# Alternating up-projection quarters with down-projection tiles, and weighting the mixers' shares of dense work, in a hybrid encoder on one core

**Profile.** One profiled execution on the slowest core, in us unless ns is written; L12 is line 12 of the kernel. 1 busy time (PEld: TensorE's weight loads), 2 busy tenths in 40 slices (PEclk: granted clock), 3 DMA queues, 4 the chain that ended last, 5 costly groups with the idle time before them and its releaser, 6 DMA issues. The chain is left out here.

```text
span 3157.0 us, 40532 instructions
## 1 busy us (share of the span) xinstructions
PE 2884.0 (91%) x16272; PEld 2360.8 (75%) x16272; DVE 1888.6 (60%) x3051; ACT 1342.6 (43%) x2131; POOL 0.2 (0%) x4
## 2 busy tenths in 40 slices
PE   5988879789899999989899999999989998999998
PEld 5967768678677778978676677887867777777787
DVE  4743755455666666655566767564656576566665
ACT  3331545345434554246533444325563354343332
POOL 0000000000000000000000000000000000000000
PEclk9987889889999999999999999999989999999999
DMA  3311101101121112211121111231111121232222
GB/s 121 111 40 42 41 27 34 54 34 61 62 73 67 67 67 100 105 67 55 46 74 67 61 67 67 74 111 54 54 61 67 61 73 55 80 107 87 100 94 80
DMA packets 64231, 218.55 MB, mean 69 GB/s; under 512 B 7342, under 2 KB 9006, under 8 KB 64046
## 3 DMA queue, kind: packets, MB, share of 16 engines
q1 hardware_dynamic: 64046, 215.98, 19.2%
HBM read 211.76 MB, written 4.19 MB: 68 GB/s over the span
## 5 line engine op out<-in xcount | busy, mean ns | idle before, releaser
L498 PE MATMUL ps<-hh,wlo 128*128 128x512 f32 x1696 | 694.0, 409 | 20.3 <-DVE hl L1403 11.1
L500 PE MATMUL ps<-hh,whi 128*128 128x512 f32 x1696 | 675.8, 398 | 0.0
L499 PE MATMUL ps<-hl,whi 128*128 128x512 f32 x1696 | 675.0, 398 | 0.0
L1355 DVE TENSOR_TENSOR wlo<-raw,whi 128x1024 fp32r<-128x1024 f32 x388 | 472.8, 1219 | 87.6 <-ACT whi L947 86.8
L947 ACT ACTIVATE whi<-raw 128x1024 fp32r<-128x1024 f32 x388 | 404.2, 1051 | 104.4 <-DMA raw<-d_w_units 104.0
L498 PEld LDWEIGHTS ps<-hh,wlo 128*128 128x128 f32 x1696 | 324.4, 191 | 99.3 <-issue 18.2
L500 PEld LDWEIGHTS ps<-hh,whi 128*128 128x128 f32 x1696 | 323.9, 191 | 73.3
L499 PEld LDWEIGHTS ps<-hl,whi 128*128 128x128 f32 x1696 | 324.5, 191 | 66.0
L498 PE MATMUL ps<-acth,wlo 128*128 128x512 f32 x704 | 301.8, 429 | 57.7 <-DVE x L1543 44.7
L1543 DVE TENSOR_TENSOR x<-x,ps 128x512 f32<-128x512 f32 x352 | 239.8, 683 | 160.2 <-PE ps L500 157.7
L499 PE MATMUL ps<-actl,whi 128*128 128x512 f32 x704 | 286.5, 407 | 0.0
(11 more groups left out here) (264 smaller groups left out, 4055.5 us busy)
## 6 DMA issues: line engine op xcount, KB each, us to landing
raw<-d_w_ffn SPq DMA_DIRECT2D x264, 512.0 KB, 3.2
raw<-d_w_units SPq DMA_DIRECT2D x124, 512.0 KB, 3.3
x<-d_x_in SPq DMA_DIRECT2D x24, 256.0 KB, 6.5
d_x_out<-x SPq DMA_DIRECT2D x16, 256.0 KB, 3.1
ropec<-d_rope SPq DMA_DIRECT2D x3, 128.0 KB, 4.1
ropes<-d_rope SPq DMA_DIRECT2D x3, 128.0 KB, 3.9
cmask<-d_chunkmask SPq DMA_DIRECT2D x1, 256.0 KB
w2s<-d_w2p SPq DMA_DIRECT2D x1, 256.0 KB
```

Source lines behind the costliest of these rows:

```text
L498: pe.matmul(out, stat[1], mov[0], start=first, stop=False)
L499: pe.matmul(out, stat[0], mov[1], start=False, stop=False)
L500: return pe.matmul(out, stat[0], mov[0], start=False, stop=last)
L1355: dve.tensor_tensor(wlo[:, SLOT[u], :, :], raw[:, SLOT[u], :].rearrange("p (k c) -> p k c", k=KT), whi[:, SLOT[u], :, :].bitcast(F32), ALU ...
```

**Timings so far.**

| what | value |
|---|---|
| time, median of 3 (lowest to highest) | 3155.12 us (3153.72 to 3170.22) |
| profiled execution: its own time, span | 3158.78 us, 3157.0 us |
| mean granted TensorE clock | 0.956 |
| TensorE (PE) busy | 2884.0 us, 91% |
| VectorE (DVE) busy | 1888.6 us, 60% |
| ScalarE (ACT) busy | 1342.6 us, 43% |
| DMA | 218.55 MB, mean 69 GB/s |

**Computes.**

```python
def encoder_layer(x, ...):                       # x: 1 x 512 x 1024
    h = rms_norm(x, norm_mix_g)
    proj = h @ w_in
    aq, ak, av, bq, bk, bv, bg, ba, cq, ck, cv, co, cg = jnp.split(proj, offsets, axis=-1)
    attn = axial_gqa_attention(aq, ak, av, ...)  # 8 heads of 64, 2 key/value heads
    gla = gla_mixer(bq, bk, bv, bg, ba, ...)     # gated linear attention, both directions, 4 heads
    mls = mlstm_mixer(cq, ck, cv, co, cg, ...)   # mLSTM, both directions, 4 heads
    x = x + concatenate([attn, gla, mls]) @ w_out
    u = centred_dwconv(rms_norm(x, norm_ffn_g) @ w_up, conv_w, conv_b)   # 2 x 2816 columns
    gate, val = jnp.split(u, 2, axis=-1)
    return x + (jax.nn.silu(gate) * val) @ w_down
```

**Patch.** In the feed-forward, slots 8 to 23 of a round used to be eight down tiles and then the eight quarters of the second up tile; now down tiles stand in the even slots and those quarters in the odd ones. VectorE's additions, the two parts of the activation, the gate steps and the weight splits move to other slots with it; the high part of the first tile's activation moves from slot 16 to slot 23, since it overwrites what the down tiles read. The split of the weights moves from every fourth slot to the slots of `SPLIT_AT`. The weight slots are handed out by the time at which a unit's last reader ends, instead of by order of use. `weave` spreads the mixers' steps by weights for each kind of stage instead of evenly: the summed weights of a pass are stretched over 276 of 288 slots of the feed-forward (184 of 188 steps of the projection for pass 0).

The unit table's other stages, the like lines of the other engines and the calls of passes 1 to 3 are left out.

```diff
-M_STEPS = 149
-M_OVER = 276
-PRELUDE, LEAD = 2, 5
+PRELUDE = 2
+
+ATT_PACE = ((5, 4.0), (34, 1.0))
+GLA_PACE = ((5, 4.0),) + ((9, 3.0), (16, 1.7)) * 2 + ((4, 2.0),)
+LSTM_PACE = ((10, 2.0), (32, 2.0), (4, 3.0))
+MIX_PACE = ((5, 2.0),)
+
+
+def pace(n):
+
+    stages = (GLA_PACE, LSTM_PACE, ATT_PACE, MIX_PACE) if n == 0 else (ATT_PACE, GLA_PACE, LSTM_PACE, MIX_PACE)
+    weights = [w for stage in stages for count, w in stage for _ in range(count)]
+    return [sum(weights[:i]) / sum(weights) for i in range(len(weights))]
+
 
...
+    def take(kind, n, i, end, width=1):
+
+        slot = min(range(NR - width + 1), key=lambda r: (max(free[r:r + width]), r))
+        for o in range(width):
+            free[slot + o] = clock[0] + end
+            units.append((kind, n, i + o))
+            slots.append(slot + o)
+
...
+    def feed_forward(n):
+        first_unit["F", n] = len(units)
+        for i, kind, j in FFN_UNITS:
+            take("F", n, i, 24 * (j // 2) + (((4, 8), (16, 24))[j % 2][kind] if kind < 2 else 47))
+        clock[0] += F_SLOTS
+
...
+SPLIT_AT = {2: 2, 4: 3, 6: 4, 10: 5, 13: 6, 20: 7}
+
+
+def split_unit(p, q):
+
+    if q not in SPLIT_AT:
+        return None
     if p == 0:
-        return {0: 0, 1: 1, 4: 2, 5: 3}.get(q)
-    base = 4 + 6 * (p - 1)
+        return SPLIT_AT[q] - 2 if q >= 6 else None
     if p == NP:
-        return {2: base, 3: base + 1}.get(q)
-    return base + q
-
-
-def weave(dense, slots, mixer, over, lead=()):
+        return N_FFN + SPLIT_AT[q] - 6 if q >= 13 else None
+    return 4 + 6 * (p - 1) + SPLIT_AT[q]
+
+
+def weave(dense, slots, mixer, shares, over):
 
 
     done = 0
     for k in range(slots):
         next(dense)
-        if k < len(lead):
-            until = sum(lead[:k + 1])
-        else:
-            until = sum(lead) + (k + 1 - len(lead)) * (M_STEPS - sum(lead)) // (over - len(lead))
-        while mixer is not None and done < min(M_STEPS, until):
+        while done < len(shares) and shares[done] * over < k + 1:
             next(mixer)
             done += 1
-    while mixer is not None and done < M_STEPS:
+    while done < len(shares):
         next(mixer)
         done += 1
     for gen in (dense, mixer):
-        if gen is not None:
-            assert next(gen, None) is None
+        assert next(gen, None) is None
 
 
...
                     for q in range(24):
                         if p == 0 and q < 8:
                             continue
-                        if 8 <= q < 16:
+                        if q >= 8 and q % 2 == 0:
                             if p >= 1:
-                                down_tile(p - 1, q - 8)
+                                down_tile(p - 1, (q - 8) // 2)
                         elif p < NP:
-                            up_quarter(q // 4 % 2, 2 * p + q // 16, q % 4)
+                            r = q if q < 8 else (q - 9) // 2
+                            up_quarter(r // 4, 2 * p + q // 8 - q // 16, r % 4)
                         yield
 
...
-            weave(in_projection(1), P_STEPS, mixers(0), P_STEPS - 4)
+            weave(in_projection(1), P_STEPS, mixers(0), pace(0), P_STEPS - 4)
             out_projection(0)
-            weave(ffn(0), PRELUDE + F_SLOTS, mixers(1), M_OVER, (LEAD,) * PRELUDE)
+            weave(ffn(0), PRELUDE + F_SLOTS, mixers(1), pace(1), F_SLOTS - 12)
...
-                        if q % 4 == 1 and slot_unit(p, q // 4) is not None:
-                            split_hi(base + slot_unit(p, q // 4) + 2)
+                        if split_unit(p, q) is not None:
+                            split_hi(base + split_unit(p, q))
                         if p >= 1 and q == 0:
                             value_start(2 * p - 1)
-                        elif p >= 1 and q == 2:
+                        elif p >= 1 and q == 3:
                             act_high(2 * p - 1)
-                        elif p < NP and q in (8 if p == 0 else 4, 20):
+                        elif p < NP and q in (8 if p == 0 else 4, 16):
                             gate_start(2 * p + q // 16)
-                        elif p < NP and q in (9 if p == 0 else 6, 22):
+                        elif p < NP and q in (9 if p == 0 else 6, 18):
                             gate(2 * p + q // 16)
                         elif p < NP and q == (10 if p == 0 else 8):
                             value_start(2 * p)
-                        elif p < NP and q == 16:
+                        elif p < NP and q == 23:
                             act_high(2 * p)
...
-                        if p >= 1 and 9 <= q <= 16:
-                            add_down(p - 1, q - 9)
-                        if q % 4 == 2 and slot_unit(p, q // 4) is not None:
-                            split_lo(base + slot_unit(p, q // 4) + 2)
-                        if p >= 1 and q == 1:
+                        if p >= 1 and q >= 9 and q % 2:
+                            add_down(p - 1, (q - 9) // 2)
+                        if q and split_unit(p, q - 1) is not None:
+                            split_lo(base + split_unit(p, q - 1))
+                        if p >= 1 and q == 0:
+                            act_low(2 * p - 2)
+                        elif p >= 1 and q == 1:
                             conv(accv, 1, 4, 2 * p - 1, v_init, v_half, v_conv)
                         elif p >= 1 and q == 2:
                             product(2 * p - 1)
-                        elif p >= 1 and q == 3:
+                        elif p >= 1 and q == 4:
                             act_low(2 * p - 1)
-                        elif p < NP and q in (8 if p == 0 else 5, 21):
+                        elif p < NP and q in (8 if p == 0 else 5, 17):
                             conv(accg, 0, 0, 2 * p + q // 16, g_init, g_half, g_conv)
                         elif p < NP and q == (10 if p == 0 else 9):
                             conv(accv, 1, 4, 2 * p, v_init, v_half, v_conv)
                         elif p < NP and q == 11:
                             product(2 * p)
-                        elif p < NP and q == 17:
-                            act_low(2 * p)
```

More of the change, by code:

```diff
@@ L92 @@
 F_SLOTS = 24 * (NP + 1)
-M_STEPS = 149
-M_OVER = 276
-PRELUDE, LEAD = 2, 5
-NR = 5
[L100 to L135, removed]
+PRELUDE = 2
[7 more added lines that the diff above has]
+    return [sum(weights[:i]) / sum(weights) for i in range(len(weights))]
+NR = 5
 def ffn_index(kind, j):
@@ L148, with unit_table, projection, output @@
 assert [i for i, _, _ in FFN_UNITS] == list(range(N_FFN))
-def slot_unit(p, q):
+def unit_table():
+    units, slots = [], []
+    first_unit = {}
+    clock = [0]
+    free = [-NR + r for r in range(NR)]
+    def take(kind, n, i, end, width=1):
[4 more added lines that the diff above has]
+            slots.append(slot + o)
+    def projection(n):
+        first_unit["P", n] = len(units)
+        for m, (kind, _) in enumerate(P_ITEMS):
+            take("P", n, FIRST_UNIT[m], 2 * (FIRST_UNIT[m] + 2 - kind), 2 - kind)
+        clock[0] += P_SLOTS
+    def output(n):
+        first_unit["O", n] = len(units)
+        for i in range(N_OUT):
+            take("O", n, i, 4 * (i + 1))
+        clock[0] += 4 * N_OUT
+    def feed_forward(n):
[3 more added lines that the diff above has]
+        clock[0] += F_SLOTS
+    projection(0)
+    projection(1)
+    output(0)
+    for n in range(1, NI):
+        if n >= NSEQ:
+            projection(n)
+        feed_forward(n - 1)
+        output(n)
+    feed_forward(NI - 1)
+    return units, slots, first_unit
+UNITS, SLOT, FIRST = unit_table()
+N_UNITS = len(UNITS)
+EARLIER = [max((v for v in range(u) if SLOT[v] == SLOT[u]), default=None) for u in range(N_UNITS)]
+NTH = [sum(SLOT[v] == SLOT[u] for v in range(u + 1)) for u in range(N_UNITS)]
+SPLIT_AT = {2: 2, 4: 3, 6: 4, 10: 5, 13: 6, 20: 7}
+def split_unit(p, q):
+    if q not in SPLIT_AT:
+        return None
     if p == 0:
-        return {0: 0, 1: 1, 4: 2, 5: 3}.get(q)
-    base = 4 + 6 * (p - 1)
+        return SPLIT_AT[q] - 2 if q >= 6 else None
     if p == NP:
-        return {2: base, 3: base + 1}.get(q)
-    return base + q
-def weave(dense, slots, mixer, over, lead=()):
+        return N_FFN + SPLIT_AT[q] - 6 if q >= 13 else None
+    return 4 + 6 * (p - 1) + SPLIT_AT[q]
+def weave(dense, slots, mixer, shares, over):
     done = 0
@@ L924, in _ @@
                 alone(in_projection(n))
-                weave(ffn(n - 1), F_SLOTS, mixers(n), M_OVER)
+                weave(ffn(n - 1), F_SLOTS, mixers(n), pace(n), F_SLOTS - 12)
                 out_projection(n)
```

**Estimate beforehand.** TensorE was taken to bound the kernel where dense work runs alone, and to wait in its in-order stream in the woven stages; 3155 - 35 - 25 + 12 = about 3107 us, 3040 to 3165 us in 8 of 10 cases.

**Outcome.** The edit saved 2.3% of the run time.

The changed kernel takes 3086.8 us (3081.94 to 3090.38, four executions) against 3157.97 us of the kernel before beside it: a ratio of 0.9773, 95% interval 0.9748 to 0.9797, about 71 us less. The profiled execution took 3088.26 us; this is its page.

The account below looks back on a forecast made before the run.

Parts of the forecast that it names:

- The down tiles: Feed-forward down tiles' waits for VectorE's additions, 44.7 us: three slots of slack, about 4.2 us, instead of one take off 35 us.
- The key transposes: Gated mixer's state-key steps get 2.8 slots instead of 1.85; their two waits, 22.2 and 14.0 us, lose about 25 us.
- Attention with half its dense work: Attention steps fall from 1.85 slots to 0.93, about 1.3 us; their two waits, 12.6 and 7.5 us, grow by 12 us.
- The rival: Roughly 130 attention steps each wait 0.7 us more: 90 us in against 60 out, about 3185 us; slower given 0.16.
- mLSTM keeps its 36.4 us: mLSTM steps in the woven stages keep 1.86 slots each, so their 36.4 us of waits stay.
- There the new order has no idle time to win.: Dense work alone, 2800 to 2900 us: TensorE busy 99.72 of 100 us with 427 matmuls, so nothing to gain.

**Why the prediction was right, and where its sizes were off.**

The forecast was 48 us less, 3107 us, inside 3040 to 3165 us; 71 us less was measured. **The main cause: TensorE waited in its own stream for VectorE in the woven stages, at the down tiles and at the gated mixer's key transposes, and the change put other matmuls into both places.** With the new order of slots alone the kernel took 3124.5 us, with the new shares alone 3136.0 us, with both 3086.8 us. The two waits fell from 44.7 to 2.3 us and from 36.2 to 12.1 us, 66 us together, but other waits grew, and TensorE's idle time fell by 46 us, from 273 to 227 us. That is close to the 48 us of the forecast, in part by luck: it took 60 us off and added 12, where 66 went and 20 came back, most of it in waits that it did not name. The other 25 us are a shorter busy time of the same matmuls, which the forecast put at nothing.

*The down tiles, 35 us taken off for a slack of three slots instead of one.* The size fits the new order alone, about 35 us, but not term by term: there these waits fell by 39.2 us, idle time by 22.8 us and busy time by 15.3 us. The reason given was only a part. With the changed kernel set back to one slot of slack (all rounds but the last, which has no up quarters) the kernel took 3103.7 us, 17 us more, not the 35 to 49 us that the order is worth; the three woven feed-forwards took 29.4 us more, and pass 0, where nothing was changed, 14.7 us less. In the last feed-forward, which runs alone, one slot cost nothing (381.0 against 380.6 us, 386.1 us in the old order). So something besides the slack helps. The order also moved VectorE's additions from eight slots in a row to every second one and shifted splits and activation steps; it came with new places for the splits and a new way of handing out weight slots as well. That the spreading makes up the rest fits the runs, but none of these was tried by itself.

*The key transposes, 25 us taken off.* Their waits fell by 24.1 us, but a wait was not its price. 13.5 us of it lay in pass 0 and won nothing: the idle time there stayed (64.2, then 64.9 us), and with even shares in pass 0 alone these waits were back at 23.4 us and the kernel took 3081.1 us, no longer than after. In the woven feed-forwards it was the other way. There the waits fell by 10.5 us (17.0 to 6.5), and with the gated mixer's steps weighted evenly, its sum kept, the three of them took 50.3 us more and the kernel 3118.0 us, 31 us more than after. In that run the key transposes waited 36.8 us, additions 10.5 us more than after (12.8 against 2.3 us), and the granted clock in the feed-forwards of passes 1 and 2 was 0.97 and 0.96 instead of 0.98. Of the 38 us that the shares bring on top of the order, some 31 lie in how the gated mixer's own dense work is placed.

*Attention with half its dense work, 12 us added.* The two waits meant grew by 4.6 us together, 20.1 to 24.7 us. The forecast left out attention's five opening steps, whose dense work doubled: their transposes of queries and keys waited 10.5 us for VectorE instead of 27.0 us. So attention as a whole waited less. The rival, 0.7 us at each of some 130 steps and 3185 us, did not come about: with about 1.3 us of dense work a step the waits became more but short, 31 of them with 20.6 us in all for the transposed probabilities.

*mLSTM keeps its 36.4 us.* Nearly: 40.5 us, though a single wait for its row terms in pass 0 grew from 2.5 to 12.0 us beside it.

*"There the new order has no idle time to win."* This step was wrong, though small. Where dense work runs alone, 100 us held 427 matmuls before and 437 after, 2.3% more, and the last feed-forward took 5.5 us less. The busy share, 99.72%, hid it: a matmul's modelled end covers a short wait. In these 100 us matmuls start about every 230 ns and are shown for some 390 ns each. Before, six down tiles began 410 to 460 ns after the matmul ahead of them and went on 330 to 340 ns later, 1.9 us lost in all, most of the time of the ten missing matmuls; after, no matmul is late. Over the whole kernel it shows in the down tiles' matmuls, whose mean fell from 429, 407 and 406 ns to 411, 399 and 400 ns; before (line, tiles, shape, count, busy us and mean ns, idle before) and after:

```profile
L498 PE MATMUL ps<-acth,wlo 128*128 128x512 f32 x704 | 301.8, 429 | 57.7 <-DVE x L1543 44.7
L499 PE MATMUL ps<-actl,whi 128*128 128x512 f32 x704 | 286.5, 407 | 0.0
L500 PE MATMUL ps<-acth,whi 128*128 128x512 f32 x704 | 286.2, 406 | 0.0
```

```profile
L523 PE MATMUL ps<-acth,wlo 128*128 128x512 f32 x704 | 289.4, 411 | 7.1 <-issue 4.8
...
L525 PE MATMUL ps<-acth,whi 128*128 128x512 f32 x704 | 281.7, 400 | 0.0
L524 PE MATMUL ps<-actl,whi 128*128 128x512 f32 x704 | 281.2, 399 | 0.0
```

These three groups lost 12.4 + 4.5 + 5.3 = 22.2 us of "busy" time without losing one matmul, part of it by the clock. The weight loads tell more than the matmul share here: their busy share in the dense stretch rose from 79.56 to 81.64, 2.6%, as the matmuls did. The Trainium skill, "Perfetto Trace Analysis", section "Identifying the Most-Contended Engine", says that the busy share of matmuls is a poor measure of how close a kernel is to its limit, since they are pipelined, and names the share of weight loads as one of two better ones. This case's trace agrees, 99.72 to 100.00 on the one row and 79.56 to 81.64 on the other.

*What the sum left out: a shorter busy time, much of it by the clock.* The same matmuls were busy for 2859.1 instead of 2884.0 us. In the feed-forward of pass 1, idle time fell by 13.2 us and busy time by 13.3 us, at a granted clock of 0.96 and then 0.98. By the clocks, 0.04 x 583.3 = 23 us were lost before and 0.02 x 556.8 = 11 us after, an estimate of 12 us that covers most of the 13.3; with clocks rounded to 0.01 it is good to some 6 us. The Trainium skill, "TensorE: Matmul & The Clock Gate", section "What's actually happening", says that the throttled clock is the default and activity releases it; between these two kernels the trace agrees, with less idle time at a higher clock. The amount of idle time doesn't set the clock by itself, though: in this same stage it was 44.1 us at a clock of 0.97 with the shares alone and 34.2 us at 0.96 with the order alone. What raised the clock stays open.

*Pass 0.* Its weave took 374.2 us before and 388.4 us in the profiled execution after, which looks like a price of the new shares. It isn't shown to be one: with even shares in pass 0 alone the kernel took 3081.1 us, ratio 0.9771 against 0.9773, and the kernel with one slot of slack in all rounds but the last, whose instructions in this stage are the same, took 373.7 us for it. Against that, three profiled kernels with the new shares took 386.6 to 388.4 us here, and three with even shares 370.8 to 378.3 us. Whether a price is left stays open.

**What to carry to other kernels.**

An engine that runs several streams in one fixed order waits where a result of another engine is due too early; find these places in its own wait rows and put independent work right there, rather than evenly. A wait row is not a price, in either direction. It can be too much: with the new order alone 39 us of waits went and only 23 us of idle time, and 13.5 us of key transposes' waits in pass 0 went for nothing, since other waits took their place. It can be too little: bringing 25 us of waits back cost 31 us, and waits of 0.2 us hid inside the busy time of matmuls. So compare the idle time and the busy time of whole stages beside the row. An experiment that tightens a wait must be looked at in the first and last rounds too, where the neighbours it counts on are missing.

**What the runs showed of the hardware.**

The granted clock can be low while TensorE shows no idle time. In pass 0 of the kernel after, where the gated mixer's scan (matmuls of 32x64 and 64x32) lies between dense ones of the projection:

```profile
280.00:300.00 20.00, 19.98 (x175) 16.16 (x171) 6.12 (x18) 2.39 (x3) 0.00 (x0) 0.61 0.22 79
300.00:320.00 20.00, 20.00 (x150) 16.29 (x150) 5.78 (x17) 0.39 (x1) 0.00 (x0) 0.50 0.00 1
```

Over 300 to 320 us TensorE was busy for all of the 20 us at a clock of 0.50, its lower level of 1.2 GHz, and it had been busy for 19.98 of the 20 us before. The same instructions of pass 0's weave took 388.4 us at a mean clock of 0.83 in the changed kernel and 373.7 us at 0.87 in the one with one slot of slack in all rounds but the last, which differs only in later stages; their idle time was the same, 64.9 and 65.1 us. So this stage's time can differ by 15 us at the same idle time, with the clock, and a difference there between two traces is no price of a change. Whether it differs from execution to execution or between the two programs is not shown: the mean clock of the whole kernel was 0.961 to 0.965 in all four executions of the one and 0.965 to 0.969 in all five of the other.
